# The first two mixers' preparation placed beside the last projections of the stage before

### What does this kernel compute?

```python
def first_block(x, ...):
    ...
        proj = h @ w_in[l]
        q_a, f_a, i_a, g_a, z_b, xbc_b, dt_b, u_c = jnp.split(proj, split_idx, axis=-1)
        y_a = hgrn2_mixer(q_a, f_a, i_a, g_a, lower_bounds[l], hgrn_norm_w[l])
        y_b = mamba2_mixer(z_b, xbc_b, dt_b, ...)
        y_c = s5_mixer(u_c, ...)
        mixed = jnp.concatenate([y_a, y_b, y_c], axis=-1).astype(h.dtype) @ w_out[l]
        ...

def hgrn2_mixer(q_raw, f_raw, i_raw, g_raw, lb, norm_w):
    q = jax.nn.silu(q_raw.astype(f32))
    log_f = jnp.logaddexp(jax.nn.log_sigmoid(zf), jnp.log(lb) + jax.nn.log_sigmoid(-zf))
    k = (1.0 - lb) * jax.nn.sigmoid(-zf)
    ...
        G = jnp.cumsum(gc, axis=2)
        o_inter = jnp.einsum('bhtk,bhkv->bhtv', qc * jnp.exp(G), state)
        ...
        new_state = (jnp.exp(G_last[:, :, 0, :])[..., None] * state
                     + jnp.einsum('bhsk,bhsv->bhkv', kc * jnp.exp(G_last - G), vc))

def mamba2_mixer(z, xbc, dt_raw, conv_w, conv_b, dt_bias, a_log, d_skip, norm_w):
    dt = jax.nn.softplus(dt_raw.astype(f32) + dt_bias.astype(f32))
    a = -jnp.exp(a_log.astype(f32))
    ...

def ssd_chunked(xdt, dA, b_h, c_h):
    a_cum = jnp.cumsum(dA, axis=-1)
    l_mat = jnp.exp(segsum(dA))
    ...
```

### What does the change do?

The first pair's loads (f and q), its activations, sums and decays, and the chunks' small vectors are taken out of the mixers' stage into generators (`sp_early`, `pe_early`, `act_early`, `dve_early`, `pool_early`) that run with the last pieces of the projections. Their buffers now lie in the columns that held the third mixer's inputs and states, so they wait for that mixer's last product and not for `c_done`. The values of the pair (V), the rest of the pairs and the chunks' loads stay behind `c_done`. The scratch tile T is there twice, one for each set. The pairs start at weave steps 0, 7 and 16 by a list, where a helper spaced them before; the first pair has fewer steps. The moved bodies are taken over as they were.

```diff
     def __init__(self, k):
-        W, sm = Region(k.sb, k.xt.a, k.work.b), Region(k.sb, k.small.a + 54, k.small.b)
+
+        at = k.work.a
+        E, W, X = Region(k.sb, at, at + 11424), Region(k.sb, k.xt.a, at), Region(k.sb, at + 11424, k.work.b)
+        sm = Region(k.sb, k.small.a + 54, k.small.b)
+        R = Region(k.sb, k.ring_at, k.ring_at + 4 * SLOT)
+        four = lambda v: v.rearrange("p (c h t) -> p c h t", c=8, h=2)
+        U = E.take(3104 - 1024)
+        Q, F = E.take(1024), E.take(TM)
+        SM = E.take(2048)
+        one = (E.take(TM), E.take(TM), E.take(1024), E.take(512))
+        self.KT = [E.take(1024), U[:, 0:1024]]
+        at = k.rows_at + k.late
+
+        self.QT = [four(v) for v in (U[:, 1024:2048], k.sb[:, at:at + 1024])]
         self.SQ, self.OT = W.take(512), W.take(512)
+        self.ins = [(Q, F, W.take(9 * 128)), (W.take(1024), W.take(TM), W.take(9 * 128))]
...
-        self.sets = [(r.take(TM), r.take(TM), r.take(1024), r.take(512), r.take(2048).rearrange("p (c h t) -> p c h t", c=8, h=2))
-                     for r in (W, R)]
-        self.T, self.KDT = R.take(TM), W.take(9 * 128)
...
+        self.sets = [one + (four(SM),), (R.take(TM), R.take(TM), R.take(1024), R.take(512), four(R.take(2048)))]
+
+        self.T = [SM[:, 0:TM], R.take(TM)]
+        self.KDT = W.take(9 * 128)
+        self.DD = [X.take(1024) for _ in range(2)]
...
 def pairs(one):
 
-    return staggered([one(i) for i in range(3)], 2, 8)
+
+    threads, live = [one(i) for i in range(3)], []
+    starts, n = [0, 7, 16], 0
+    while threads or live:
+        if threads and n == starts[-len(threads)]:
+            live.append(threads.pop(0))
+        for t in list(live):
+            if next(t, "end") == "end":
+                live.remove(t)
+        n += 1
+        yield
+
+
+def sp_pair(k, g, i):
+
+    Q, F, V = k.a.ins[i % 2]
+    g.dma(F, k.dr["f_s"][i]).then_inc(*k.land(f"f in {i % 2}", "f in", i))
+    g.dma(Q, k.dr["q_s"][i]).then_inc(*k.land(f"q in {i % 2}", "q in", i))
+
+
+def sp_early(k, g):
+    g.wait_ge(*k.past("y", 1, 1))
+    for p in (("q", 0, 0), ("q", 0, 1), ("f", 0, 0), ("f", 0, 1), ("f", 0, 2)):
+        g.wait_ge(*k.past("st free", use_of(k.c, p)))
+    sp_pair(k, g, 0)
 
 
 def sp_hgrn(k, g):
...
     c_done(k, g)
-    fetch(0)
-    fetch(1)
+    values(0)
+    sp_pair(k, g, 1)
+    values(1)
 
     def one(i):
         if i == 2:
             pair_left(k, g, 0)
-            fetch(2)
-        for _ in range(10):
+            sp_pair(k, g, 2)
+            values(2)
+        for _ in range(10 if i else 8):
...
+def pe_early(k, g):
+    S = k.a
+    B = [4, 5, 6, 7]
+    for _ in range(59):
+        yield
...
+    g.mm(b[:, 64:70], k.ones[0:NM, :], DA[0:NM, 0:6]).then_inc(*k.up("ssd products", "cum"))
...
+    g.tr(b[0:48, 0:128], S.v["AC"][:, 6:54], k.ident).then_inc(*k.up("ssd products", "ac turned"))
...
+def act_pair_exp(k, g, i):
...
+    pair_left(k, g, i - 2)
+    if i:
+        g.wait_ge(*k.past("kdt", i - 1, 1))
+    g.wait_ge(*k.past("f in", i))
+    g.act(T, F, ACT.Abs).then_inc(*k.up("hgrn acts", "abs f", i))
+    g.wait_ge(*k.past("abs f", i))
+    g.act(T, T, ACT.Exp, scale=-1.0).then_inc(*k.up("hgrn acts", "exp f", i))
+
+
+def act_pair_log(k, g, i):
...
+    g.wait_ge(*k.past("exp f", i))
+    g.act(T, T, ACT.Ln, bias=1.0).then_inc(*k.up("hgrn acts", "ln f", i))
+    g.act(KK, F, ACT.Sigmoid, scale=-1.0).then_inc(*k.up("hgrn acts", "kk", i))
+
+
+def act_pair_decays(k, g, i):
...
+    g.wait_ge(*k.past("g", i))
+    if i:
+        g.wait_ge(*k.past("states ready", i - 1, 7))
+    g.act(QG, G[:, NM:], ACT.Exp).then_inc(*k.up("hgrn acts", "exp g", i))
+    g.act(S.EGL[:, 0:1], G[:, NM - 1:NM], ACT.Exp).then_inc(*k.up("hgrn acts", "egl0", i))
+    g.act(S.EGL[:, 1:9], G[:, NM + 127::128], ACT.Exp).then_inc(*k.up("hgrn acts", "egl", i))
+    for c in range(9):
+        lo, n = (0, NM) if c == 0 else (NM + 128 * (c - 1), 128)
+        ins = g.act(KD[:, lo:lo + n], G[:, lo:lo + n], ACT.Exp, scale=-1.0, bias=G[:, lo + n - 1:lo + n])
+    ins.then_inc(*k.up("hgrn acts", "kd exp", i))
+
+
+def act_early(k, g):
+
+    S, P, v = k.a, k.P, k.a.v
+    DT, x1, x4 = v["DT"], v["x1"], v["x4"]
+    for _ in range(54):
+        yield
+    g.wait_ge(*k.past("ssd p", "dt"))
+    g.act(x1, DT, ACT.Abs).then_inc(*k.up("ssd acts", "dt abs"))
+    g.wait_ge(*k.past("dt abs"))
+    g.act(x1, x1, ACT.Exp, scale=-1.0).then_inc(*k.up("ssd acts", "dt exp"))
+    g.act(S.an, P["m2_a_log"], ACT.Exp).then_inc(*k.up("ssd acts", "an"))
+    act_pair_exp(k, g, 0)
+    g.wait_ge(*k.past("ssd p", "w"))
+    g.act(x4, v["x2"], ACT.Ln).then_inc(*k.up("ssd acts", "dt ln"))
+    act_pair_log(k, g, 0)
+    yield
+    yield
+    act_pair_decays(k, g, 0)
+    for _ in range(3):
+        yield
+    g.wait_ge(*k.past("ac turned"))
+    g.cp(S.ACT, k.bank("ac turned")[0:48, 0:128]).then_inc(*k.drain("ssd acts", "ac turned"))
+    g.act(v["EA"], v["AC"], ACT.Exp).then_inc(*k.up("ssd acts", "ea"))
+    g.wait_ge(*k.past("al"))
+    g.act(v["EL"], v["AL"], ACT.Exp).then_inc(*k.up("ssd acts", "el"))
+    g.wait_ge(*k.past("ds0"))
+    g.act(v["DS"], v["DS"], ACT.Exp).then_inc(*k.up("ssd acts", "ds"))
+
+
...
+def dve_pair_sum(k, g, i):
...
+    pair_left(k, g, i - 2)
+    g.wait_ge(*k.past("kk", i))
+    g.stt(F, F, 0.0, T, MIN, SUB).then_inc(*k.up("hgrn vec", "log f", i))
+    g.wait_ge(*k.past("log f", i))
+    g.scan(G, S.MK, F, 0.0).then_inc(*k.up("hgrn vec", "g", i))
+
+
+def dve_pair_keys(k, g, i):
...
+    g.wait_ge(*k.past("kd exp", i))
+    g.tt(KD, KD, KK, MUL).then_inc(*k.up("hgrn vec", "kd", i))
+
+
+def dve_early(k, g):
+    S, P, v = k.a, k.P, k.a.v
+    for _ in range(54):
+        yield
...
+    g.wait_ge(*k.past("zeros"))
+    g.wait_ge(*k.past("drain", "part", "dt", 0, "meta"))
+    then(g.tt(v3(DT)[:, 1:9], v3(k.DTR[:, 0:48]), bc(P["m2_dt_bias"], [128, 8, 6], 1), ADD), "dt0")
+    then(g.tt(DT[0:NM, 0:6], k.DTR[0:NM, 48:54], P["m2_dt_bias"][0:NM, :], ADD), "dt")
+    g.wait_ge(*k.past("dt exp"))
...
+    then(g.tt(v3(DA), v3(DT), bc(S.an, [128, 9, 6], 1), MUL), "da")
+    yield
+    g.wait_ge(*k.past("mk"))
+    dve_pair_sum(k, g, 0)
+    yield
+    yield
+    dve_pair_keys(k, g, 0)
+    yield
+    yield
+    b = k.bank("cum")
+    g.wait_ge(*k.past("cum"))
+    g.cp(AC[:, 6:54], b[:, 6:54]).then_inc(*k.up("ssd vec", "ac0"))
...
+    g.cp(AL, b[:, 64:118]).then_inc(*k.drain("ssd vec", "cum"))
+    k.also("al")
+    g.wait_ge(*k.past("al"))
+    g.tt(DS, AL, AC, SUB).then_inc(*k.up("ssd vec", "ds0"))
+    g.wait_ge(*k.past("ds"))
+    g.tt(DS, DS, DT, MUL).then_inc(*k.up("ssd vec", "dds"))
+
+
...
-def pool_hgrn(k, g):
-    S, P = k.a, k.P
-    c_done(k, g)
+def pool_early(k, g):
+    S, v = k.a, k.a.v
+    g.wait_ge(*k.past("states", 1, 1, 3))
     g.zero(S.MK, 1.0).then_inc(*k.up("hgrn pool", "mk", 0))
     g.wait_ge(*k.past("mk", 0))
     g.zero(S.MK[:, 0:1]).then_inc(*k.up("hgrn pool", "mk", 1))
     g.wait_ge(*k.past("mk", 1))
     g.zero(S.MK[:, NM::128]).then_inc(*k.up("hgrn pool", "mk"))
+    g.wait_ge(*k.past("drain", "y", 1, 1))
     for x in range(2):
         g.zero(S.KT[x]).then_inc(*k.up("hgrn pool", "kt zero", x))
         g.wait_ge(*k.past("kt zero", x))
         for p in range(2):
             g.zero(S.QT[x][64 * p:64 * p + 64, :, 1 - p]).then_inc(*k.up("hgrn pool", "qt zero", x, p))
             g.wait_ge(*k.past("qt zero", x, p))
+    g.wait_ge(*k.past("glu", 1, 1))
+    g.zero(v["DT"]).then_inc(*k.up("ssd pool", "zeros", 0))
+    g.zero(v["AC"]).then_inc(*k.up("ssd pool", "zeros"))
+
+
...
 def tensor_program(k, g):
     pe_x(k, g)
-    weave(pe_s5(k, g), pe_proj(k, g))
+    weave(pe_s5(k, g), pe_proj(k, g), pe_early(k, g))
     weave(pe_hgrn(k, g), pe_ssd(k, g))
...
-    weave(act_s5(k, g), act_proj(k, g))
+    weave(act_s5(k, g), act_proj(k, g), act_early(k, g))
...
-    weave(dve_s5(k, g), dve_proj(k, g))
+    weave(dve_s5(k, g), dve_proj(k, g), dve_early(k, g))
...
     weave(pool_s5(k, g), pool_proj(k, g))
+    pool_early(k, g)
...
     sp_c(k, g)
+    sp_early(k, g)
```

### What does the profiler show before the change?

How to read it: one execution, slowest core, us unless ns; L and a number is a source line. 1 busy time by engine, 2 the same in 40 slices (tenths; PEclk the granted TensorE clock), 3 DMA queues, 4 the chain that set the end, 5 groups by cost and what they waited for, 6 DMA issues and landing times.

```text
span 3303.0 us, 36117 instructions
## 1 busy us (share of the span) xinstructions
PE 3039.2 (92%) x15317; PEld 2500.1 (76%) x15317; DVE 1425.8 (43%) x2120; ACT 864.9 (26%) x1225; POOL 744.4 (23%) x481
## 2 busy tenths in 40 slices
PE   8889956589999999999999899799999999999997
PEld 7768745567888888878977899666667878778785
DVE  4776547756333333336244244311135433344335
ACT  3211245431211112222246122211112322222221
POOL 0342301013212212223312355201212111111113
PEclk9989967789999999999999999899999999999998
DMA  4112131221111111111111100211121111111112
GB/s 139 57 53 71 48 94 47 76 96 51 51 46 44 51 52 39 51 51 59 54 39 39 58 14 20 77 38 52 38 89 39 42 48 51 38 51 50 41 51 77
DMA packets 152513, 180.46 MB, mean 55 GB/s; under 512 B 6353, under 2 KB 127889, under 8 KB 152353
## 3 DMA queue, kind: packets, MB, share of 16 engines
q1 hardware_dynamic: 143680, 166.51, 16.2%
q10 hardware_dynamic: 8672, 11.65, 1.0%
HBM read 158.05 MB, written 20.09 MB: 54 GB/s over the span
## 4 chain that ended last, share of the span: by engine, by line
PE 78%; DVE 11%; ACT 3%; POOL 3%; issue 2%; DMA 2%; SPq 0%; ACTq 0%; DVEq 0%; POOLq 0%
PE bank L127 76%; DVE f L158 5%; POOL f L158 3%; DVE f L166 2%; DVE f L175 1%; PE bank L142 1%; ACT f L147 1%; DVE r L158 1%; ACT r L150 1%; DMA f<-gr_s 1%; ACT f L150 1%; DVE f L163 1%; DMA f<-x 0%; DVE f L184 0%; DMA f<-w_in 0%
## 5 line engine op out<-in xcount | busy, mean ns | idle before, releaser
L127 PE MATMUL bank<-r,r 128*128 128x512 f32 (+4 forms) x11592 | 2451.9, 372 | 47.7 <-DVE r L158 25.0
L127 PEld LDWEIGHTS bank<-r,r 128*128 128x128 f32 x11592 | 2020.4, 190 | 470.2 <-issue 51.9
L158 POOL TENSOR_TENSOR f<-f 128x512 f32<-128x512 f32 (+5 forms) x252 | 332.9, 1327 | 1647.1 <-ACT f L147 588.1
L158 DVE TENSOR_TENSOR f<-f,bank 128x512 f32<-128x512 f32 (+2 forms) x519 | 318.5, 635 | 451.3 <-PE bank L127 449.6
L158 DVE TENSOR_TENSOR r<-f,r 128x512 fp32r<-128x512 f32 (+3 forms) x169 | 227.7, 1354 | 507.0 <-ACT r L150 507.0
L127 PE MATMUL bank<-f 128*128 128x128 f32 (+7 forms) x2344 | 329.4, 306 | 74.7 <-DVE f L158 44.0
L150 ACT ACTIVATE r<-f 128x2048 fp32r<-128x2048 f32 (+2 forms) x217 | 278.8, 1308 | 427.0 <-DMA f<-w_up 184.4
L127 PEld LDWEIGHTS bank<-f 128*128 128x128 f32 (+2 forms) x2344 | 282.7, 203 | 106.8 <-issue 44.8
L166 DVE SCALAR_TENSOR_TENSOR f<-f,f 128x1024 f32<-128x1024 f32 (+3 forms) x169 | 202.4, 1205 | 350.5 <-ACT f L147 321.5
L150 ACT ACTIVATE f<-bank 128x512 f32<-128x512 f32 (+8 forms) x340 | 170.5, 509 | 640.7 <-PE bank L127 581.0
L147 ACT ACTIVATE f<-bank 128x512 f32<-128x512 f32 (+1 forms) x175 | 92.0, 527 | 892.7 <-PE bank L127 889.1
(11 more groups left out here) (32 smaller groups left out, 551.8 us busy)
## 6 DMA issues: line engine op xcount, KB each, us to landing
f<-w_in SPq DMA_DIRECT2D x31, 1024.0 KB, 5.4
f<-w_up SPq DMA_DIRECT2D x44, 512.0 KB, 5.2
f<-w_mlp_in SPq DMA_DIRECT2D x16, 1024.0 KB, 5.5
f<-w_mlp_out SPq DMA_DIRECT2D x16, 1024.0 KB, 4.9
f<-w_down SPq DMA_DIRECT2D x11, 1024.0 KB, 5.0
f<-w_out SPq DMA_DIRECT2D x8, 1024.0 KB, 5.2
f<-x_spill SPq DMA_DIRECT2D x4, 2048.0 KB, 11.6
f<-x SPq DMA_DIRECT2D x4, 1024.0 KB, 11.5
```

Of the source, the lines that this page charges most:

```text
L127: return self.g.matmul(out, lhs, rhs, start=start, stop=stop, skip_group_check=True)
L158: return self.g.tensor_tensor(out, a, b, op)
```

### How fast was the old version?

| | us |
|---|---|
| median of three runs | 3301.83 |
| lowest, highest | 3300.44, 3305.82 |
| profiled execution's own time | 3304.84 |
| its span in the trace | 3303.0 |
| PE busy in the span | 3039.2 (92%) |
| DVE, ACT, POOL busy | 1425.8, 864.9, 744.4 |

### What did the forecast say?

The prediction took the first pair's preparation, chunk vectors and decay store and reload, serial after the projections, to start both mixers late. Rows 19 us earlier, less 1 us, gave 3301.8 - 18 = 3284 us, range 3275 to 3295.

### Faster or slower?

The edit saved 0.75% of the run time.

| | before | after |
|---|---|---|
| median, us | 3302.28 | 3280.70 |
| lowest, highest, us | 3300.44, 3305.82 | 3277.64, 3283.24 |
| ratio, 95% interval | | 0.9925 (0.9913 to 0.9937) |
| span of the profiled execution, us | 3303.0 | 3275.8 |
| its granted TensorE clock, mean | 0.955 | 0.959 |

What follows compares the result with a forecast made beforehand.

Steps and rivals of the forecast that it cites:

- four passes, the decays and some six table loads: ScalarE under the last projections: moved work near 19 us with waits, in some 22 us of room from 404.91 us.
- the last drain within a microsecond or two of 428 us: End of the projections on ScalarE: the moved work just fits, so the last drain stays near 428 us.
- The decays were put at 4.20 us: ScalarE's moved work: the first pair's decays counted as 4.20 us of the near 19 us.
- 2.2 MB of loads ahead of the decays' store: Turn to the mixers: values and second pair load ahead of the decay store, about 7 us at 302 GB/s.
- the rows near 444 us: Turn to the mixers: first decay rows arrive near 444 instead of 463 us, 19 us earlier.
- 430.3 + 7 + 1.5 = 438.8: Turn: last projection store ends about 430.3 us, loads take about 7 us, the decay store 1.5 us.
- 4.3 and 1 for its neighbours: Turn, after the decay store: broadcast reload of the decays 4.3 us, with about 1 us of neighbours.
- the order of the work behind the turn: Mixers' stage after the first rows: order stays the same, one weave step less throughout.
- the whole shift of 19 us, less 1: From the turn to the kernel's end: the whole shift arrives, less 1 us, so 18 us off 3301.8 us.
- strongest way to no gain: Last projections: ScalarE's moved work holds the last drains, store some 15 us late, then 3300 us; chance of same 0.08.

### Why the prediction came out as it did, and the step that failed

**The cause.** The kernel became faster (ratio 0.9925, interval 0.9913 to 0.9937) because the first pair's preparation, together with the chunks' small vectors, left the path between the last projection and the first two mixers. In the traces the first cumulated-decay rows arrived at 444.33 us instead of 463.08, and the states of the first pair (seven operations of 128x64 on VectorE) began at 450.39 instead of 468.70. With all of the moved work put behind the end of the projections again, new buffers kept, the states came at 468.25 us and the kernel was back at a ratio of 0.9987 (0.9978 to 0.9996). A higher clock is not the cause: between the last drain and the third pair's states TensorE was busy for 100.78 us before and 99.94 after, and behind them the same 531 matmuls stand in stretches of 128.12 and 127.98 us, at a mean granted clock of 0.81 in both. The lead is 24.16 us ahead of that stretch and 24.30 behind it.

**ScalarE has the room.** The prediction said that four passes, the decays and some six table loads would just fit under the last projections, with the last drain within a microsecond or two of 428 us. This held: the last drain started at 427.17 us, after 3.18 us of waiting for TensorE. Six table loads of 1.28 us stand ahead of the last drain and a seventh behind it, and each delays the operation behind it by hardly more than itself: a load at 413.57 us, the next drain at 414.87. The Trainium skill, in "ScalarE activation tables: per-element evaluation and per-set limits", section "What a function is on this engine", puts functions of different sets one table load of 1283 ns apart; the trace agrees with 1.28 us. The decays were put at 4.20 us and took 3.80, since the row that was read held two operations of the chunks' vectors as well.

**What stays behind the turn.** Where the projections' stage gives way to the mixers', the prediction put 2.2 MB of loads ahead of the decays' store and the rows near 444 us. This held in sum (444.33), with two errors that cancelled: the store landed at 440.31 us where 430.3 + 7 + 1.5 = 438.8 had been put, and the reload took 4.01 us where 4.3 and 1 for its neighbours had been put. Issued behind those loads the store took 5.77 us, 3.47 of it in SP's issue; issued alone, before the change, it took 1.52, and issued 4.55 us later after the last drain, with the chunks' small vectors alone late, it was past in 1.53. The Trainium skill, in "DMA: Bandwidth & Descriptors", section "Two DMAs through the same engine are not ordered", says that descriptors of one queue of one DMA engine start in order; the 5.77 us agree with that.

**The step that failed.** The prediction took the order of the work behind the turn for the same, and so let the whole shift of 19 us, less 1, reach the end: 3284 us. The order was not the same on ScalarE. With the new starts of the pairs, the second pair's passes went ahead of a chunk's copy and squares, which had waited 0.96 us for TensorE and 1.82 us for VectorE. VectorE's operation ahead of the second pair's scan had waited 4.48 us for ScalarE's passes, and now did not wait. From the first pair's states to that scan passed 40.55 us instead of 45.14. With the old spacing put into the changed kernel it was 45.15 us (ratio 0.9943), with the new spacing alone in the kernel before 40.57 us (ratio 0.9994, interval 0.9985 to 1.0003). So the missing term is 4.6 us by the traces; the times alone do not show it, since the interval with the old spacing (0.9929 to 0.9957) overlaps that of the change, and the one with the new spacing alone holds 1. Worked out with it, the sum is 3301.8 - 18.3 - 4.6 = 3278.9 us, against 3280.7 measured and 3284 predicted. That the sum comes within 2 us is in part luck, since by the ratio the gain is 24.8 us and not 21.6.

**Which of the two moved parts counts.** The prediction took both as one sum. With only the chunks' small vectors late, the states came 23.92 us after the last drain began, against 23.22 after the change: 0.7 us, since the loads covered them. With only the pair's part late it was 31.97 us, 8.75 more. With everything late it was 468.25 - 427.10 = 41.15 us, 17.9 more. That is 8.5 us more than the two parts alone, but they are not all that was late: GpSimd's fills of the buffers were late too, 5.80 us from 430.16 us on, and ScalarE's first small operation waited for them until 436.70. In the two other kernels the fills stayed early. Behind the fills both parts went through ScalarE and VectorE one behind the other, from 436.70 us to the issue of the decays' store at 455.43, where one part alone can run beside the loads. No run parts the fills from this order, so how much of the 8.5 us belongs to each stays open.

**The rival that did not happen.** The prediction's strongest way to no gain was that the moved work would hold the last drains and make the last store of the projections 15 us late. Two of the four drains did come late, but TensorE went on, and the last store was issued at 427.80 us.

**What stays open.** The profiled executions differ by 27.2 us, of which 22.9 are there at the second pair's scan and 24.2 at the third pair's states. Where the 1.3 us between the two come from stays open. The last 2.9 lie in the 2558 us behind the mixers' stage and are within what runs of one kernel differ by (before: 3300.44 to 3305.82).

### What carries over to other kernels?

Look for the work between two stages that needs only early outputs of the first stage, and ask which buffers, semaphores and program order really hold it back; here a wait for everything held back work whose inputs were in DRAM long before (the stores of f were issued by 326.5 us). When a part is moved, price it with its partner late and early, since one of two parts may be hidden behind loads in any case (0.7 us here), and count what goes along with them on other engines, here 5.80 us of fills on GpSimd. When a helper that spaces generators is rewritten, compare the program order of every engine, not only the number of steps: a step taken earlier on ScalarE was worth 4.6 us in the traces here.

### What did the runs show of the hardware?

In this kernel a small store paid for the loads issued before it: the 48x128 store of the decays took 1.52 us alone and 5.77 us behind some 2.2 MB of loads, and 3.47 us of that passed in SP's issue itself. A switch of ScalarE's table cost the load of 1.28 us and hardly more: the next operation began 1.30 us after the load did. TensorE's mean granted clock in the mixers' stage differed between traces of kernels that had the same work there: 0.74 with the change and 0.64 with the chunks' small vectors late, over 382 and 381 matmuls, which kept it busy for 61.78 and 69.86 us.
